# Splitting the last two rounds of gathered sums of a PEER feed-forward between VectorE and TensorE

## The chip, the cores and the metric

One Trainium2 chip, one core. The time of a kernel is the device time in microseconds (us), the median of several runs. Everything is float32.

## The reference, cut to what matters

The block has a mixing sub-layer and then a PEER feed-forward over 16384 experts. The change touches the end of the second one and the final norm. Of every token 128 experts are picked (8 heads, 16 each), and their `v` rows are summed with weights:

```python
def block(args):
    hx, ei, gi = args                       # 128 tokens, their 128 indices, their gates
    u_sel = expert_u[ei]
    act = jax.nn.gelu(jnp.einsum("tkd,td->tk", u_sel, hx), approximate=False) * gi
    return jnp.einsum("tk,tkd->td", act, expert_v[ei])
...
x = x + gt2[:, None, :] * peer_ffn(h, ...)  # 256 tokens x 2048 columns
return rms_norm(x, final_g)
```

## The kernel before

The 256 tokens are two tiles (t = 0 and 1) of 128 partitions. The 2048 output columns are two halves (i = 0 and 1). The low half of the expert sum is dense: a weight matrix of all 16384 experts (`WT`) multiplies the whole streamed table `v_lo` on TensorE, 128 blocks of 512 KB, into PSUM banks 0 to 3. The high half is gathered: for each of 128 selections j of a tile, GpSimd issues an indirect DMA that brings one row of `v_hi` for every token into one of eight slots (512 KB), and VectorE multiplies it with the token's weight and adds it to a sum in PSUM (`sums`). A gather into a slot is issued only after the row before it in that slot has been used. The first 16 selections of tile 0 are done on TensorE instead, as products with a diagonal matrix that holds the weights (`pv_sum`). At the end VectorE multiplies each of the four sums with `gt2` and adds it to x (`add_out`, two passes), ScalarE takes sums of squares and square roots, VectorE scales (`finish`), and four stores write the output.

Of the kernel before, what the change touches and what calls it, by code (L numbers as in the profile page):

```python
# [4 lines left out]
P = 128  # L5
D = 2048
SEQ = 256
NT = SEQ // P
KT = D // P
GW = 1024  # L10
# [9 lines left out]
NK = 128  # L20
NSEL = NH * TOPK
SLOT = 2048
NW = 8
# [27 lines left out]
def build(nc, x, ada_q, ada_w, weights_in, ws_t, w2, a2, g2, keys_t, peer_u, v_lo, v_hi,  # L51
          cols, mats, masks, vg, vb, og, lng, lnb, n2g, fg, out):
    f32, u32, u16, u8 = mybir.dt.float32, mybir.dt.uint32, mybir.dt.uint16, mybir.dt.uint8
    ALU, ACT, AX = mybir.AluOpType, mybir.ActivationFunctionType, mybir.AxisListType
    ds = bass.ds
    ctx = ExitStack()
    with ctx:
# [11 lines left out]
        ACC = sb("ACC", [P, 2 * SLOT])  # L69
# [7 lines left out]
        ST = sb("ST", [P, 64])  # L77
# [8 lines left out]
        ident, ones, blk = MAT[:, 0, :], MAT[:, 1, :], MAT[:, 2, :]  # L86
# [5 lines left out]
        x3 = XW[:, :].rearrange("p (t d) -> p t d", t=NT)  # L92
# [41 lines left out]
        gt2b, fgr = HT[:, 0:D], HT[:, D:2 * D]  # L134
# [16 lines left out]
        dots = M[:, 6400:6656].rearrange("p (t s) -> p t s", t=NT)  # L151
# [5 lines left out]
        vsum = [[PS[:, 4 * i + 2 * t:4 * i + 2 * t + 2, :].rearrange("p b n -> p (b n)") for i in range(2)] for t in range(NT)]  # L157
# [11 lines left out]
        S = {n: sem(n) for n in names}  # L169
# [3 lines left out]
        g_slot = [sem(f"g_slot{i}") for i in range(NW)]  # L173
        uslot = [slot(6), slot(7), slot(8), slot(9), slot(10), M[:, 0:D], M[:, D:2 * D], M[:, 2 * D:3 * D]]
        vslot = [PT[:, i * GW:(i + 1) * GW] for i in range(6)] + [ACC[:, 0:GW], ACC[:, GW:2 * GW]]
# [28 lines left out]
        Q0_LANDED = [16 * 7, 16 * 7, 16 * 6, 16 * 6]  # L204
        PM0 = 8
        prod = [PT[:, D:2 * D], PT[:, 2 * D:3 * D]]
        hrow = [PS[:, 4 * t:4 * t + 4, :].rearrange("p b n -> p (b n)") for t in range(NT)]
        def pooled(t, b):
            return t == 1 and b < 15 or t == 0 and b >= PM0
# [4 lines left out]
        USED_U = used_after(1, 15, 7)  # L214
        NPV = 16
# [107 lines left out]
        @block.gpsimd  # L323
        def _(pool):
            for n in range(4 * QU, (NB - 1) * KT):
                b, k = n // KT, n % KT
                pool.wait_ge(S["ada_used"], n - NA + 1)
                pool.wait_ge(S["w_used"], 10 + (n - 4 * QU) // 2)
                pool.dma_start(slot(NW + n % NA), ada_w[(b - 2) * KT + k, :, :])\  # L329
                    .then_inc(a_slot[n % NA], 16)  # L330
            pool.wait_ge(S["w_used"], 44)
            for i in range(2):
                nc.gpsimd.memset(HT[:, i * SLOT:(i + 1) * SLOT], 0.0).then_inc(S["kar_zero"], 1)
            pool.wait_ge(S["wkv_in"], 1)
            pool.wait_ge(S["vn_ready"], NT)
            for k in range(KT):
                if k >= 2:
                    pool.wait_ge(S["ada_used"], (NB - 1) * KT + gt2_before(k) + 1)
                pool.dma_start(slot(8 + GT2_SLOT[k]), ada_w[(NB - 3) * KT + k, :, :])\
                    .then_inc(S[f"ld_gt2_{GT2_SLOT[k]}"], 16)  # L340
            def multiply(t, b):
                n = pm_count(t, b)
                pool.wait_ge(g_slot[NW - 1], 16 * (16 * t + b + 1))
                if n >= 2:
                    pool.wait_ge(S["pm_sum"], n - 1)
                nc.gpsimd.tensor_tensor(prod[n % 2], uslot[NW - 1], h3[:, t, :], ALU.mult).then_inc(S["pm_used"], 1)  # L346
            for ps in range(4):
                t = ps % 2
                table, gslot = (peer_u, uslot) if ps < 2 else (v_hi, vslot)
                for j in range(NSEL):  # L350
                    b, sl = j // NW, j % NW
                    if ps < 2:
                        if j % 32 == 0:
                            pool.wait_ge(S[f"idx{t}_ready"], j // 16 + 2)
                        pt, pb = (t, b - 1) if b else (t - 1, 15)
                        if pt < 0:
                            if j >= 5:
                                pool.wait_ge(S["used"], NW)
                        elif sl == NW - 1 and pooled(pt, pb):
                            multiply(pt, pb)  # L360
                            pool.wait_ge(S["pm_used"], pm_count(pt, pb) + 1)
                        else:
                            pool.wait_ge(S["used"], NW + used_after(pt, pb, sl))
                    elif ps == 2 and j < NW:
                        pool.wait_ge(S["sm_in"], NT)
                        pool.wait_ge(S["pm_sum"], pm_count(1, 14) + 1)
                        pool.wait_ge(S["used"], NW + used_after(1, 15, j))
                    elif ps == 2 and j < NW + NPV:
                        pool.wait_ge(S["vs_used"], j + 1 - NW)
                    else:  # L370
                        pool.wait_ge(S["used"], USED_U + NSEL * (ps - 2) + j + 1 - NPV)
                    pool.indirect_dma_start(  # L372
                        gslot[sl], None, table,
                        bass.IndirectOffsetOnAxis(ap=eidx[:, t, j:j + 1], axis=0),
                    ).then_inc(g_slot[sl], 16)
        @block.tensor
        def _(pe):
            mm, tr = nc.tensor.matmul, nc.tensor.transpose
# [32 lines left out]
            for q in range(4):  # L411
                pe.wait_ge(S["ada_acc"], q + 1)
                for b in range(2):
                    for j in range(4 * q, 4 * q + 4):
                        last = mm(PS[:, 6, b * KT + j:b * KT + j + 1], acc[b][:, j * P:(j + 1) * P], ones[:, 0:1],
                                  start=True, stop=True)
# [385 lines left out]
            for i1 in range(NK):  # L802
                pe.wait_ge(w_slot[i1 % 4], landed(i1 % 4, "v", i1))
                for t in range(NT):
                    for i in range(2):
                        last = mm(PS[:, 2 * t + i, :], WT[t][:, i1, :], vstream[i1 % 4][:, i * 512:(i + 1) * 512],  # L806
                                  start=(i1 == 0), stop=(i1 == NK - 1))
                last.then_inc(S["vs_used"], 1)
        @block.scalar
        def _(act):  # L810
            act_ = nc.scalar.activation
# [269 lines left out]
                one_hot_half(g)  # L1081
            wt_out(62)
            wt_out(63)
            for n, (t, i) in enumerate(((0, 1), (1, 1), (0, 0), (1, 0))):
                act.wait_ge(S["x_out"], n + 1)
                act_(vsum[t][i], x3[:, t, i * GW:(i + 1) * GW], ACT.Square, accum_out=ST[:, 28 + 2 * t + i:29 + 2 * t + i])\  # L1086
                    .then_inc(S["out_sumsq"], 1)
                if i == 0 and t == 1:
                    for tt in range(NT):
                        act.wait_ge(S["out_var"], tt + 1)  # L1090
                        act_(ST[:, 60 + 2 * tt:61 + 2 * tt], ST[:, 60 + 2 * tt:61 + 2 * tt], ACT.Sqrt).then_inc(S["out_std"], 1)
        @block.vector
        def _(dve):
            v = nc.vector
# [365 lines left out]
            def sums(t, i0, i1):  # L1460
                with dve.Fori(i0, i1) as i:
                    for s in range(NW):
                        dve.wait_ge(g_slot[s], i * 16 + 16 * (16 * (t + 2) + 1))
                        v.scalar_tensor_tensor(vsum[t][1], vslot[s], dots[:, t, ds(i * NW + s, 1)], vsum[t][1],  # L1464
                                               ALU.mult, ALU.add).then_inc(S["used"], 1)
                        dve.wait_ge(S["used"], i * NW + (NW + USED_U - NPV + 128 * t + s + 1))
# [19 lines left out]
            def add_out(t, i):  # L1486
                cs = slice(i * GW, (i + 1) * GW)
                own(v.tensor_tensor(vsum[t][i], vsum[t][i], gt2b[:, cs], ALU.mult))
                own(v.tensor_tensor(x3[:, t, cs], x3[:, t, cs], vsum[t][i], ALU.add), S["x_out"])  # L1489
            def finish(t):  # L1490
                var, rstd = ST[:, 60 + 2 * t:61 + 2 * t], ST[:, 61 + 2 * t:62 + 2 * t]
                dve.wait_ge(S["out_std"], t + 1)
                own(v.reciprocal(rstd, var))
                for i in range(2):
                    cs = slice(i * GW, (i + 1) * GW)
                    own.post(v.scalar_tensor_tensor(h3[:, t, cs], x3[:, t, cs], rstd, fgr[:, cs], ALU.mult, ALU.mult),
                        S["out_ready"])
# [57 lines left out]
            sums(0, 2, 16)  # L1555
            dve.wait_ge(S["ld_fin"], 32)
            add_out(0, 1)
            sums(1, 0, 16)
            add_out(1, 1)
            dve.wait_ge(S["vs_used"], NPV + NK)  # L1560
            for t in range(NT):
                add_out(t, 0)
            for t in range(NT):
                dve.wait_ge(S["out_sumsq"], 3 + t)
                var = ST[:, 60 + 2 * t:61 + 2 * t]
                own(v.tensor_tensor(var, ST[:, 28 + 2 * t:29 + 2 * t], ST[:, 29 + 2 * t:30 + 2 * t], ALU.add))
                mean_eps(var, var, D, 1e-6, S["out_var"])
            for t in range(NT):
                finish(t)
_COLS = [("c", 16), ("ada_b", 96), ("norm1_g", 16), ("rwkv_mu", 27), ("rwkv_w0", 8), ("rwkv_a0", 8),  # L1570
         ("rwkv_kk", 8), ("rwkv_ka", 8), ("rwkv_rk", 8), ("gmlp_bs", 8)]

# [51 lines left out]
```

## Time and profile before

| what | value |
|---|---|
| time, median of 3 runs (lowest to highest) | 2072.79 us (2069.86 to 2083.16) |
| the profiled execution's own time | 2084.07 us |
| its span | 2082.0 us |
| TensorE busy, share of the span | 1420.6 us, 68% |
| VectorE busy | 1485.0 us, 71% |
| ScalarE busy | 432.6 us, 21% |
| GpSimd busy | 675.9 us, 32% |
| gathered rows of `v_hi` on VectorE (line 1464), x240 | 232.0 + 77.4 us busy |
| last dense product on TensorE (line 806) ends at | 2038.6 us |

Times inside the kernel are us from the span's start. The chain of waits is followed back from the last instruction: over the whole span it lies 32% on VectorE, 32% on DMA and 23% on TensorE. The profiled execution was slower than the median run, so differences inside it are to be taken off the median, not off its span.

### The profile page before, as it was taken

Reading aid. Unit: us, or ns where it says so; the run is one execution under the profiler, and the core shown is the slowest. Engines: PE = TensorE matmul, PEld = TensorE weight load, DVE = VectorE, ACT = ScalarE, POOL = GpSimd, SP = SyncE. Lnnn points to the kernel's source line nnn. Section 1 sums busy time; section 2 is a strip of 40 time slices with the busy share of each in tenths; the row PEclk is TensorE's granted clock in tenths of the full one; section 3 lists DMA queues with packets and bytes.
Section 4 is the critical chain, followed back from the end, with each engine's and each line's share of the span. In section 5 each row is a group of like instructions: output and inputs, shape, how many; then the busy total and the mean of one; then the engine's idle time right before and its main releaser. Section 6 shows DMA issues by size and latency. Waiting matters only on the chain.

```text
span 2082.0 us, 15000 instructions
## 1 busy us (share of the span) xinstructions
PE 1420.6 (68%) x5046; PEld 824.4 (40%) x5046; DVE 1485.0 (71%) x1816; ACT 432.6 (21%) x910; POOL 675.9 (32%) x605
## 2 busy tenths in 40 slices
PE   2899997989999998990000011211269999999991
PEld 2444544479888544440000011211245444444440
DVE  5745578767462225579998999999778665666667
ACT  2000111412121011011010155676755000000000
POOL 0001110010000002337565565566633444444442
PEclk8999996989898999995555555555579999999996
DMA  9999993023223555999999999999976999999996
GB/s 395 422 396 411 401 401 130 1 91 122 81 82 142 236 214 210 422 375 385 346 367 422 422 422 386 420 402 411 421 283 232 413 413 414 412 413 413 413 413 242
DMA packets 122021, 676.56 MB, mean 325 GB/s; under 512 B 13568, under 2 KB 13888, under 8 KB 65248
## 3 DMA queue, kind: packets, MB, share of 16 engines
q0 software_dynamic: 82944, 469.80, 56.3%
q1 hardware_dynamic: 38912, 205.84, 24.6%
q8 instruction: 40, 0.66, 0.1%
q14 instruction: 29, 0.24, 0.0%
q10 hardware_dynamic: 96, 0.03, 0.0%
HBM read 673.49 MB, written 2.13 MB: 324 GB/s over the span
## 4 chain that ended last, share of the span: by engine, by line
DVE 32%; DMA 32%; PE 23%; issue 8%; POOL 2%; ACT 2%; DVEq 0%; SPq 0%; POOLq 0%; ACTq 0%
DVE RING L1458 16%; DMA ACC<-in_v_hi,RING 9%; DMA RING<-in_peer_u,RING 9%; DMA PT<-in_v_hi,RING 9%; PE PS L646 5%; DVE PS L1464 4%; PE PS L386 3%; DMA RING<-in_ada_q 3%; PE PS L427 2%; PE PS L636 2%; PE PS L629 2%; DMA RING<-in_ada_w 2%; PE PS L773 1%; PE PS L607 1%; PE PS L796 1%
## 5 line engine op out<-in xcount | busy, mean ns | idle before, releaser
L372 POOL DMA_INDIRECT RING<-in_peer_u,RING x256 | 291.3, 1138 | 503.5 <-DVE RING L1458 256.1
L806 PE MATMUL PS<-H,RING 128*128 128x512 f32 x1024 | 441.7, 594 | 3.8 <-DMA H<-in_v_lo 3.1
L1458 DVE SCALAR_TENSOR_TENSOR RING<-RING,PS 128x2048 f32<-128x2048 f32 x169 | 379.3, 2284 | 24.0 <-DMA RING<-in_peer_u,RING 22.0
L1464 DVE SCALAR_TENSOR_TENSOR PS<-PT,RING,PS 128x1024 f32<-128x1024 f32 x180 | 232.0, 1289 | 119.1 <-DMA PT<-in_v_hi,RING 112.7
L386 PE MATMUL PS<-RING 128*128 128x512 f32 (+1 forms) x704 | 298.5, 584 | 0.4 <-ACT MODT L865 0.4
L806 PEld LDWEIGHTS PS<-H,RING 128*128 128x128 f32 x1024 | 195.0, 191 | 249.8 <-issue 245.1
L796 PE MATMUL PS<-ACC 128*128 128x128 f32 x512 | 99.0, 359 | 233.4 <-ACT ACC L1039 229.8
L372 POOL DMA_INDIRECT PT<-in_v_hi,RING x192 | 180.9, 942 | 228.2 <-DVE PS L1464 186.8
L386 PEld LDWEIGHTS PS<-RING 128*128 128x128 f32 x704 | 134.8, 193 | 156.1 <-issue 151.8
L796 PEld LDWEIGHTS PS<-ACC 128*128 128x128 f32 x512 | 88.2, 260 | 250.4 <-ACT ACC L1039 239.2
L780 PE MATMUL PS<-MAT,PT 128*128 128x128 f32 x2 | 0.9, 447 | 251.5 <-DVEq L1469 251.5
L1458 DVE SCALAR_TENSOR_TENSOR RING<-RING,H 128x2048 f32<-128x2048 f32 x64 | 144.3, 2290 | 37.3 <-DMA RING<-in_peer_u,RING 36.2
L1113 DVE SCALAR_TENSOR_TENSOR ACC<-RING,COL,ACC 128x2048 f32<-128x2048 f32 x45 | 105.8, 2352 | 62.1 <-DMA RING<-in_ada_w 61.7
L329 POOL DMA_DIRECT2D RING<-in_ada_w x48 | 26.6, 555 | 296.7 <-PE PS L427 141.4
L646 PE MATMUL PS<-RING 128*128 128x512 f32 x256 | 115.3, 609 | 0.7 <-ACT RING L934 0.7
L1464 DVE SCALAR_TENSOR_TENSOR PS<-ACC,RING,PS 128x1024 f32<-128x1024 f32 x60 | 77.4, 1289 | 40.0 <-DMA ACC<-in_v_hi,RING 38.2
L346 POOL TENSOR_TENSOR PT<-RING,H 128x2048 f32<-128x2048 f32 x23 | 104.1, 4527 | 0.6
L1086 ACT ACTIVATE PS<-XW 128x1024 f32<-128x1024 f32 x4 | 4.1, 1028 | 473.6 <-DVE XW L1489 473.6
L780 PEld LDWEIGHTS PS<-MAT,PT 128*128 128x128 f32 x2 | 0.4, 205 | 251.8 <-DVEq L1469 251.8
L427 PE MATMUL PS<-RING 128*128 128x512 f32 x192 | 89.5, 629 | 9.1 <-DVE RING L1156 9.1
L1009 ACT ACTIVATE PT<-PT 128x2048 f32<-128x2048 f32 x23 | 43.9, 1909 | 235.7 <-POOL PT L346 235.7
L372 POOL DMA_INDIRECT ACC<-in_v_hi,RING x64 | 60.7, 949 | 70.4 <-DVE PS L1464 55.9
(285 smaller groups left out, 1876.4 us busy)
## 6 DMA issues: line engine op xcount, KB each, us to landing
RING<-in_weights_in SPq DMA_DIRECT2D x79, 1024.0 KB, 10.8
RING<-in_ada_w POOLq DMA_DIRECT2D x64, 1024.0 KB, 8.5
H<-in_v_lo SPq DMA_DIRECT2D x128, 512.0 KB, 6.7
RING<-in_ada_q SPq DMA_DIRECT2D x32, 1024.0 KB, 17.1
XW<-in_x SPq DMA_DIRECT2D x2, 2048.0 KB, 8.6
RING<-mod_rows SPq DMA_DIRECT2D x4, 1024.0 KB, 10.7
RING<-in_peer_u,RING POOLq DMA_INDIRECT x256, 12.6
PT<-in_v_hi,RING POOLq DMA_INDIRECT x192, 14.1
```

What stands on the lines that cost most here:

```text
L346: nc.gpsimd.tensor_tensor(prod[n % 2], uslot[NW - 1], h3[:, t, :], ALU.mult).then_inc(S["pm_used"], 1)
L372: pool.indirect_dma_start(gslot[sl], None, table, bass.IndirectOffsetOnAxis(ap=eidx[:, t, j:j + 1], axis=0),).then_inc(g_slot[sl], 16)
L386: last = mm(PS[:, bank + t, 0:width], ht3[:, kt, t * P:(t + 1) * P], w[:, k, :], start=(kt == 0), stop=(kt == KT - 1))
L427: last = mm(PS[:, 2 * g + t, :], ht3[:, kt, t * P:(t + 1) * P], w[:, k, :], start=(kt == 0), stop=(kt == KT - 1))
L629: mm(PS[:, 2 + g, (pos % 4) * P:(pos % 4 + 1) * P], Yi[n % 2][:, pos, :], Q[:, l, pos, :], start=True, stop=True)
L646: last = mm(PS[:, 4 * t + g, :], ht3[:, 4 * kq + k, t * P:(t + 1) * P], w[:, k, :], start=(first and k == 0), stop=(last_ and k == 3))
L796: last = mm(PS[:, g % 2, k * P:(k + 1) * P], RL[:, g % 2, 0, k, :], RL[:, g % 2, 1, k, :], start=True, stop=True)
L806: last = mm(PS[:, 2 * t + i, :], WT[t][:, i1, :], vstream[i1 % 4][:, i * 512:(i + 1) * 512], start=(i1 == 0), stop=(i1 == NK - 1))
L1009: act_(prod[n % 2], prod[n % 2], ACT.Copy, accum_out=dots[:, t, b * NW + NW - 1:b * NW + NW])\
L1113: v.scalar_tensor_tensor(a, w, ck, a, ALU.mult, ALU.add).then_inc(S["ada_used"], 1)
L1458: v.scalar_tensor_tensor(uslot[sl], uslot[sl], 1.0, hrow[t] if in_psum else h3[:, t, :], ALU.mult, ALU.mult, accum_out=dots[:, t, j:j + 1] ...
L1464: v.scalar_tensor_tensor(vsum[t][1], vslot[s], dots[:, t, ds(i * NW + s, 1)], vsum[t][1], ALU.mult, ALU.add).then_inc(S["used"], 1)
```

## The change

Of selections 112 to 127 of tile 1 (rounds b = 14 and 15 of eight slots), those in slots 4 to 7 are taken from VectorE. ScalarE makes a diagonal matrix for each of the eight, TensorE multiplies it with the gathered rows, after the dense sum, into the two banks that held tile 0's high half (already added to x by then). GpSimd waits for TensorE's count in those slots. VectorE adds the dense halves of both tiles between its four rows of round 14 and its four of round 15, and adds tile 1's high half in two parts, its own and TensorE's. The variance and the finish of tile 0 now come before those of tile 1.

```diff
+        EB, ES = 14, 4
+        ends = [(b, s) for b in range(EB, 16) for s in range(ES, NW)]
+        end_diag = [ACC[:, 2048 + n * P:2048 + (n + 1) * P] for n in range(len(ends))]
...
+                    elif ps == 3 and b > EB and sl >= ES:
+                        pool.wait_ge(S["vs_used"], NPV + NK + ends.index((b - 1, sl)) + 1)
+                    elif ps == 3 and b > EB:
+                        pool.wait_ge(S["used"], NW + USED_U - NPV + NSEL + EB * NW + sl + 1)
...
+            pe.wait_ge(S["diag_ready"], NPV + len(ends))
+            pe.wait_ge(S["out_sumsq"], 1)
+            for n, (b, s) in enumerate(ends):
+                pe.wait_ge(g_slot[s], 16 * (3 * 16 + b + 1))
+                for i in range(2):
+                    last = mm(vsum[0][1][:, i * 512:(i + 1) * 512], end_diag[n], vslot[s][:, i * 512:(i + 1) * 512],
+                              start=(n == 0), stop=(n == len(ends) - 1))
+                last.then_inc(S["vs_used"], 1)
...
-            for n, (t, i) in enumerate(((0, 1), (1, 1), (0, 0), (1, 0))):
+            act.wait_ge(S["wt_ps"], 64)
+            for n, (b, s) in enumerate(ends):
+                j = b * NW + s
+                act_(end_diag[n], ident, ACT.Copy, scale=dots[:, 1, j:j + 1]).then_inc(S["diag_ready"], 1)
+            for n, (t, i) in enumerate(((0, 1), (0, 0), (1, 0), (1, 1))):
...
-                if i == 0 and t == 1:
-                    for tt in range(NT):
-                        act.wait_ge(S["out_var"], tt + 1)
-                        act_(ST[:, 60 + 2 * tt:61 + 2 * tt], ST[:, 60 + 2 * tt:61 + 2 * tt], ACT.Sqrt).then_inc(S["out_std"], 1)
+                if n in (1, 3):
+                    act.wait_ge(S["out_var"], t + 1)
+                    act_(ST[:, 60 + 2 * t:61 + 2 * t], ST[:, 60 + 2 * t:61 + 2 * t], ACT.Sqrt).then_inc(S["out_std"], 1)
...
-            sums(1, 0, 16)
-            add_out(1, 1)
-            dve.wait_ge(S["vs_used"], NPV + NK)
-            for t in range(NT):
-                add_out(t, 0)
-            for t in range(NT):
-                dve.wait_ge(S["out_sumsq"], 3 + t)
+            sums(1, 0, EB)
+            def variance(t):
+                dve.wait_ge(S["out_sumsq"], 2 * t + 2)
                 var = ST[:, 60 + 2 * t:61 + 2 * t]
...
-            for t in range(NT):
-                finish(t)
+            for b in range(EB, 16):
+                if b == 15:
+                    dve.wait_ge(S["vs_used"], NPV + NK)
+                    add_out(0, 0)
+                    add_out(1, 0)
+                for s in range(ES):
+                    dve.wait_ge(g_slot[s], 16 * (3 * 16 + b + 1))
+                    v.scalar_tensor_tensor(vsum[1][1], vslot[s], dots[:, 1, b * NW + s:b * NW + s + 1], vsum[1][1],
+                                           ALU.mult, ALU.add).then_inc(S["used"], 1)
+                    dve.wait_ge(S["used"], NW + USED_U - NPV + NSEL + EB * NW + (b - EB) * ES + s + 1)
+            variance(0)
+            hi = slice(GW, 2 * GW)
+            own(v.tensor_tensor(vsum[1][1], vsum[1][1], gt2b[:, hi], ALU.mult))
+            own(v.tensor_tensor(x3[:, 1, hi], x3[:, 1, hi], vsum[1][1], ALU.add))
+            dve.wait_ge(S["vs_used"], NPV + NK + len(ends))
+            own(v.tensor_tensor(vsum[0][1], vsum[0][1], gt2b[:, hi], ALU.mult))
+            own(v.tensor_tensor(x3[:, 1, hi], x3[:, 1, hi], vsum[0][1], ALU.add), S["x_out"])
+            finish(0)
+            variance(1)
+            finish(1)
```

## Rows read from the trace of the kernel before

**Rows 1.** Timeline of VectorE, 2020 to 2082 us: start us, us, instructions [idle before]

```profile
2039.58 8.46 DVE L1464 SCALAR_TENSOR_TENSOR PS<-PT,RING,PS 128x1024 f32<-128x1024 f32 x6 [0.65 <-DVE PS L1464]
...
2063.26 1.23 DVE L1488 TENSOR_TENSOR PS<-PS,RING 128x1024 f32<-128x1024 f32 x1 [0.21 <-DVE PS L1464]
2064.53 1.22 DVE L1489 TENSOR_TENSOR XW<-XW,PS 128x1024 f32<-128x1024 f32 x1
...
2072.08 0.16 DVE L1566 TENSOR_TENSOR ST<-ST 128x1 f32<-128x1 f32 x1 [0.90 <-ACT PS L1086]
...
2073.59 0.16 DVE L1493 RECIPROCAL ST<-ST 128x1 f32<-128x1 f32 x1 [1.17 <-ACT ST L1091]
```

**Rows 2.** DMA view, 2034 to 2062 us: busy tenths in 40 slices; issues by line

```profile
DMA  9999999999999999999999999999997100000000
...
PT<-in_v_hi,RING POOLq DMA_INDIRECT x9, 6.7
```

**Rows 3.** Costliest groups of the page: TensorE's dense products

```profile
L806 PE MATMUL PS<-H,RING 128*128 128x512 f32 x1024 | 441.7, 594 | 3.8 <-DMA H<-in_v_lo 3.1
```

## The prediction

> Through most of the gathered sums the DMA engines set the pace, but not at the very end: from 2039.58 us VectorE takes a row every 1.43 us with no wait for DMA (six in 8.46 us), and its first closing add starts at 2063.26 us [rows 1], while the DMA engines fall idle at about 2055.7 us (31 of 40 slices of 0.7 us) [rows 2]. So the end is VectorE's queue, and everything before round 14 stays.
>
> Eight rows leave VectorE. Rounds 14 and 15 took 23.7 us with their loop steps; eight rows take 8 x 1.43 = 11.4 us, so about 12.2 us go [rows 1]. Tile 1's high half now needs two more passes, 1.23 + 1.22 us with gaps 2.5 us more. Before, VectorE idled 0.90 + 1.17 us for ScalarE's last square and square root; tile 0's finish now covers most of that, about 1.5 us [rows 1]. Sum: 12.2 - 2.5 + 1.5 = 11.2 us less.
>
> TensorE's part should be hidden. Two products of 594 ns make 1.2 us a row, about as fast as rows land, and the last lands near 2055.7 us [rows 2, 3], so TensorE ends near 2057 us. VectorE would end its last row near 2056.1 us (2039.58, eight rows of 1.43, four passes of 1.26) and its first two passes near 2058.9 us [rows 1]. Gathers for slots 4 to 7 now wait for TensorE, but 6.7 us from issue to landing is some five rows of queue [rows 2], so the DMA engines stay fed.
>
> Strongest way to the other side: TensorE runs slower after the dense sum, lets those slots go late, the gathers drain and the last lands some 12 us later, which gives back all of it and ends near 2074 us.
>
> I predict 2061.6 us, with a range of 2054 to 2070 us. Chances: faster by over 1% 0.04, within 1% 0.94, slower by over 1% 0.02.

## The result and the profile after

The changed kernel takes 2070.57 us (median of 7 runs, 2065.1 to 2075.95). The kernel before, run beside it and counted with its first three runs, takes 2082.4 us (median of 7, 2069.86 to 2085.06). The ratio is 0.9945, 95% interval 0.9921 to 0.997: faster by 0.55%, about 11.5 us. The profiled execution of the changed kernel took 2075.37 us, its span is 2073.4 us.

In the profiles the comparison is made inside the program. "The stretch" below is the time from VectorE's first row of round 14 of tile 1 to the end of the span. It holds nearly all that the change touches, and nothing of what the two kernels do the same way before it. It was 2082.0 - 2039.58 = 42.4 us before [rows 1] and 2073.4 - 2040.41 = 33.0 us after: 9.4 us less. That row is "the marker" below.

The page of the changed kernel, its head and the row that answers to [rows 3]:

```profile
span 2073.4 us, 15023 instructions
...
PE 1437.9 (69%) x5078; PEld 833.2 (40%) x5078; DVE 1477.4 (71%) x1810; ACT 434.8 (21%) x918; POOL 673.0 (32%) x605
...
L813 PE MATMUL PS<-H,RING 128*128 128x512 f32 x1024 | 441.7, 595 | 3.9 <-DMA H<-in_v_lo 3.2
```

The timeline of VectorE in the changed kernel, 2015 to 2074 us (start us, us, instructions, idle before), answers to [rows 1]:

```profile
2040.41 5.27 DVE L1589 SCALAR_TENSOR_TENSOR PS<-PT,RING,PS 128x1024 f32<-128x1024 f32 x4 [0.22 <-DVE PS L1482]
...
2050.75 5.26 DVE L1589 SCALAR_TENSOR_TENSOR PS<-PT,RING,PS 128x1024 f32<-128x1024 f32 x4
...
2057.70 1.22 DVE L1595 TENSOR_TENSOR XW<-XW,PS 128x1024 f32<-128x1024 f32 x1
2061.74 1.23 DVE L1597 TENSOR_TENSOR PS<-PS,RING 128x1024 f32<-128x1024 f32 x1 [2.82 <-PE PS L821]
...
2067.53 0.16 DVE L1511 RECIPROCAL ST<-ST 128x1 f32<-128x1 f32 x1 [0.34 <-ACT ST L1109]
```

VectorE is ready for TensorE's part at 2058.92 us and then stands idle for 2.82 us, the new wait of this kernel. The wait for ScalarE's square root has shrunk to 0.34 us. The same stretch on TensorE, which did nothing there before (its last dense product ended at 2038.6 us):

```profile
2014.67 25.91 PE L813 MATMUL PS<-H,RING 128*128 128x512 f32 x60
2044.55 5.23 PE L821 MATMUL PS<-PT,ACC 128*128 128x512 f32 x8 [3.96 <-DMA PT<-in_v_hi,RING]
2049.61 3.60 PE L821 MATMUL PS<-ACC 128*128 128x512 f32 x8
2054.49 3.70 PE L821 MATMUL PS<-PT,ACC 128*128 128x512 f32 x8 [1.28 <-DMA PT<-in_v_hi,RING]
2058.03 3.60 PE L821 MATMUL PS<-ACC 128*128 128x512 f32 x8
```

Each line with L821 is two gathered rows, and has eight records. So a row is four records, and not the two products of the source. A record is 0.59 us long, and the next one starts 0.43 us after it: eight take 7 x 0.43 + 0.59 = 3.60 us, and a row takes 4 x 0.43 = 1.72 us. The first two rows took 5.2 us, as the granted clock fell to the lower of its two levels while TensorE was idle. The windows view (us, busy, granted clock, DMA share, GB/s) shows it, 1.00 being 2.4 GHz and 0.50 being 1.2 GHz:

```profile
2040.00:2044.50 4.50, 0.59 (x2) 0.98 1.03 412
2044.50:2047.00 2.50, 2.46 (x3) 0.50 1.02 418
2047.00:2050.00 3.00, 3.00 (x7) 0.88 1.02 412
```

GpSimd issues the gather for TensorE's fifth row, the first of round 15, when TensorE has used the first row of that slot:

```profile
2048.34 0.94 POOL L379 DMA_INDIRECT PT<-in_v_hi,RING  x1 [1.46 <-PE PS L821]
```

The chain of waits of the changed kernel (start us, us, what) now ends in this gather, TensorE's last four rows and VectorE's passes behind them:

```profile
2048.34 6.12 DMA PT<-in_v_hi,RING
...
2054.49 7.15 PE PS L821 x16
```

The DMA view that answers to [rows 2], again for 2034 to 2062 us, shows the engines busy until about 34 of 40 slices of 0.7 us, 2057.5 us, and the last of the eight gathers still on their way when VectorE had done its rows:

```profile
DMA  9999999999999999999999999989999984000000
...
PT<-in_v_hi,RING POOLq DMA_INDIRECT x9, 7.4
```

### The profile page after: what moved, and what is told of

Same layout as the page of the kernel before. It is cut to its first block, busy times and chain, and to the rows that moved or that the text cites. A ratio compares the mean times of both kernels' runs of the same rounds, so it can differ in the third digit from the quotient of the medians.

```text
span 2073.4 us, 15023 instructions
## 1 busy us (share of the span) xinstructions
PE 1437.9 (69%) x5078; PEld 833.2 (40%) x5078; DVE 1477.4 (71%) x1810; ACT 434.8 (21%) x918; POOL 673.0 (32%) x605
## 4 chain that ended last, share of the span: by engine, by line
DMA 33%; DVE 31%; PE 25%; issue 7%; POOL 2%; ACT 2%; DVEq 0%; SPq 0%; POOLq 0%
DVE RING L1476 16%; DMA PT<-in_v_hi,RING 10%; DMA ACC<-in_v_hi,RING 9%; DMA RING<-in_peer_u,RING 9%; PE PS L653 5%; PE PS L393 4%; DMA RING<-in_ada_q 3%; DVE PS L1482 2%; DMA RING<-in_ada_w 2%; PE PS L434 2%; PE PS L643 2%; PE PS L636 2%; PE PS L780 1%; PE PS L614 1%; PE PS L803 1%
## 5 line engine op out<-in xcount | busy, mean ns | idle before, releaser
L813 PE MATMUL PS<-H,RING 128*128 128x512 f32 x1024 | 441.7, 595 | 3.9 <-DMA H<-in_v_lo 3.2
L1482 DVE SCALAR_TENSOR_TENSOR PS<-PT,RING,PS 128x1024 f32<-128x1024 f32 x168 | 216.6, 1289 | 118.1 <-DMA PT<-in_v_hi,RING 113.0
L1482 DVE SCALAR_TENSOR_TENSOR PS<-ACC,RING,PS 128x1024 f32<-128x1024 f32 x56 | 72.2, 1289 | 36.9 <-DMA ACC<-in_v_hi,RING 35.9
## 6 DMA issues: line engine op xcount, KB each, us to landing
RING<-in_peer_u,RING POOLq DMA_INDIRECT x256, 12.6
PT<-in_v_hi,RING POOLq DMA_INDIRECT x192, 14.1
```

## The experiments

Every run is compared by the stretch in its profile, since the differences to be told apart are 1 to 5 us and the medians of one kernel's runs are known only to some 5 us. Each kernel has one profile, so how much the stretch itself scatters was not measured. VectorE's rows and passes take the same time in all of them; TensorE's first two rows, the same code each time, took 5.23, 6.23 and 6.58 us in the three kernels where the clock had fallen before them. The kernel before took 2080.16 us (median of 31 runs) beside the first four, and 2080.28 us (median of 19) beside the last two.

### Rows written out, nothing else

```diff
-            sums(1, 0, 16)
+            sums(1, 0, 14)
+            for b in range(14, 16):
+                for s in range(NW):
+                    dve.wait_ge(g_slot[s], 16 * (3 * 16 + b + 1))
+                    v.scalar_tensor_tensor(vsum[1][1], vslot[s], dots[:, 1, b * NW + s:b * NW + s + 1], vsum[1][1],
+                                           ALU.mult, ALU.add).then_inc(S["used"], 1)
+                    dve.wait_ge(S["used"], NW + USED_U - NPV + NSEL + b * NW + s + 1)
```

> The kernel before, with rounds 14 and 15 of tile 1 written out row by row on VectorE instead of run in the loop; nothing else. Measure: the stretch from the first row of round 14 to the end of the span, 42.4 us before and 33.0 us with the whole change. In the changed kernel written-out rows follow each other every 1.32 us, in the loop every 1.43 us, and each round of the loop costs about 0.9 us more. If that pace belongs to the written-out form, 16 rows take 21.1 us in place of 23.5 us and the stretch is about 40.0 us (2.4 us less), which is a quarter of the gain with no row moved. Rival (the gain is all from rows moved to TensorE): the stretch stays at 42.4 us.

Measured: 2079.71 us (median of 10), ratio 1.0003 (0.9978 to 1.0027). The stretch is 2064.2 - 2024.25 = 39.95 us, 2.5 us less than before. VectorE's timeline in this kernel:

```profile
2024.25 7.91 DVE L1562 SCALAR_TENSOR_TENSOR PS<-PT,RING,PS 128x1024 f32<-128x1024 f32 x6 [0.22 <-DVE PS L1464]
2032.20 2.62 DVE L1562 SCALAR_TENSOR_TENSOR PS<-ACC,RING,PS 128x1024 f32<-128x1024 f32 x2
2034.85 7.91 DVE L1562 SCALAR_TENSOR_TENSOR PS<-PT,RING,PS 128x1024 f32<-128x1024 f32 x6
```

Six rows take 7.91 us here and 8.46 us in the loop [rows 1], and round 15 follows round 14 with no step between. So the first theory holds to 0.1 us and 2.5 of the 9.4 us need no row moved; 0.12% of the whole is too little for the medians to show. This profiled execution also reached round 14 some 15 us sooner than that of before, and the kernel's median is no better for it: that is scatter, and it is why only the stretch is compared.

### The new order, all rows on VectorE

The split is taken out of the changed kernel; the order of the closing work stays.

```diff
-        EB, ES = 14, 4
+        EB, ES = 14, 8
...
-            pe.wait_ge(S["diag_ready"], NPV + len(ends))
-            pe.wait_ge(S["out_sumsq"], 1)
...
-            own(v.tensor_tensor(x3[:, 1, hi], x3[:, 1, hi], vsum[1][1], ALU.add))
-            dve.wait_ge(S["vs_used"], NPV + NK + len(ends))
-            own(v.tensor_tensor(vsum[0][1], vsum[0][1], gt2b[:, hi], ALU.mult))
-            own(v.tensor_tensor(x3[:, 1, hi], x3[:, 1, hi], vsum[0][1], ALU.add), S["x_out"])
+            own(v.tensor_tensor(x3[:, 1, hi], x3[:, 1, hi], vsum[1][1], ALU.add), S["x_out"])
```

> The changed kernel with all sixteen rows back on VectorE (written out), the dense adds still between the rounds, tile 0's variance and finish still first, one pair of passes for tile 1's high half, no product on TensorE after the dense sum. Theory (most of the gain is the rows moved): 16 rows 21.1 us, four dense passes 5.0, variance 0.4, two passes 2.5, then 9.2 us to the end as in the changed kernel: the stretch from round 14's first row is 38.2 us, 4.2 us less than before and 5.2 us more than the whole change. Rival (the order of the closing work does it, rows moved to TensorE are given back in waits for it): within 1.5 us of the whole change, 33 to 34.5 us.

Measured: 2078.15 us (median of 10), ratio 0.9984 (0.9961 to 1.0006). The stretch is 2076.0 - 2037.71 = 38.29 us. VectorE's timeline:

```profile
2037.71 7.92 DVE L1587 SCALAR_TENSOR_TENSOR PS<-PT,RING,PS 128x1024 f32<-128x1024 f32 x6 [0.22 <-DVE PS L1480]
...
2053.35 7.92 DVE L1587 SCALAR_TENSOR_TENSOR PS<-PT,RING,PS 128x1024 f32<-128x1024 f32 x6
2061.30 2.62 DVE L1587 SCALAR_TENSOR_TENSOR PS<-ACC,RING,PS 128x1024 f32<-128x1024 f32 x2
...
2070.13 0.16 DVE L1509 RECIPROCAL ST<-ST 128x1 f32<-128x1 f32 x1 [0.34 <-ACT ST L1107]
```

The first theory holds to 0.1 us here too, and the rival (33 to 34.5 us) falls. The order is worth 39.95 - 38.29 = 1.7 us (ScalarE's squares and roots are covered), and moving eight rows is worth 38.29 - 32.99 = 5.3 us. The interval of the ratio includes 1, while that of every kernel with the split is clear of it.

### The dense adds behind the rows

```diff
-                if b == 15:
-                    dve.wait_ge(S["vs_used"], NPV + NK)
-                    add_out(0, 0)
-                    add_out(1, 0)
...
+            dve.wait_ge(S["vs_used"], NPV + NK)
+            add_out(0, 0)
+            add_out(1, 0)
             variance(0)
```

> The changed kernel with the four dense passes moved from between the rounds to behind VectorE's last row; everything else as in the change. Theory (TensorE ends last: it ended 21.2 us after round 14's first row, and VectorE stood 2.82 us before it): VectorE's rows of round 15 then wait for their gathers until about 14 us, the adds end at about 18.7, the first two passes at about 21.2, and the stretch stays at 33.0 us, at most 33.5. Rival (VectorE's queue sets the end, as the prediction has it, so that 5.0 us of passes placed behind the rows are paid in full once the wait of 2.8 us is used up): 35.2 us or more.

Measured: 2071.92 us (median of 10), ratio 0.9949 (0.993 to 0.9968). The stretch is 2075.3 - 2041.47 = 33.83 us. VectorE's timeline:

```profile
2041.47 5.26 DVE L1585 SCALAR_TENSOR_TENSOR PS<-PT,RING,PS 128x1024 f32<-128x1024 f32 x4 [0.22 <-DVE PS L1482]
2050.40 5.26 DVE L1585 SCALAR_TENSOR_TENSOR PS<-PT,RING,PS 128x1024 f32<-128x1024 f32 x4 [3.66 <-DMA PT<-in_v_hi,RING]
...
2063.64 1.23 DVE L1596 TENSOR_TENSOR PS<-PS,RING 128x1024 f32<-128x1024 f32 x1
```

The result lies 0.3 us over the bound that was given and 1.4 us below the rival, so neither was met. With the passes placed last, VectorE waits 3.66 us for round 15's gathers, and its wait for TensorE (2.82 us in the changed kernel) is gone. 5.0 us of passes were moved, and 4.2 of them fall into time in which VectorE would have waited anyway. TensorE ended at 2062.8 us, 21.3 us after round 14's first row, as in the changed kernel (21.2).

### Buffers of their own for TensorE's last gathers

The four gathers of round 15 that TensorE uses go into the dense stream's buffers, so they don't wait for TensorE's rows of round 14. (Semaphores that the program has done with count their landings.)

```diff
-                        pool.wait_ge(S["vs_used"], NPV + NK + ends.index((b - 1, sl)) + 1)
+                        pool.wait_ge(S["vs_used"], NPV + NK)
...
-                        gslot[sl], None, table,
+                        vstream[sl - ES] if ps == 3 and b > EB and sl >= ES else gslot[sl], None, table,
...
```

> The changed kernel with the four gathers of round 15 that TensorE uses going into four buffers of the dense stream, free since the dense sum ended, so that GpSimd doesn't wait for TensorE's rows of round 14 before it issues them. Theory (TensorE is short of speed, 1.72 us a row at the full clock and 3.4 us for its first row at the half clock; rows of round 14 end 12.7 us after round 14's first row): the fifth row can begin only 1.3 us earlier than the 14.1 us of the changed kernel, so TensorE ends about 1.2 us earlier, VectorE's wait of 2.82 us falls to about 1.6, the stretch to about 31.8 us. Rival (the wait of the gathers for TensorE's release is what makes it late): VectorE's wait goes to zero and the stretch to 30.2 us.

Measured: 2068.09 us (median of 10), ratio 0.9952 (0.9927 to 0.9977). The stretch is 2068.7 - 2035.65 = 33.05 us, and VectorE's wait is 2.89 us: nothing gained, which neither theory had. VectorE's marker, the issue of the first of the four gathers, and TensorE's timeline:

```profile
2035.65 5.26 DVE L1590 SCALAR_TENSOR_TENSOR PS<-PT,RING,PS 128x1024 f32<-128x1024 f32 x4 [0.22 <-DVE PS L1483]
2042.43 0.94 POOL L380 DMA_INDIRECT H<-in_v_hi,RING  x1 [0.30 <-issue]
2039.80 6.58 PE L822 MATMUL PS<-PT,ACC 128*128 128x512 f32 x8 [4.30 <-DMA PT<-in_v_hi,RING]
2046.22 3.60 PE L822 MATMUL PS<-ACC 128*128 128x512 f32 x8
2049.81 7.13 PE L822 MATMUL PS<-H,ACC 128*128 128x512 f32 x16
```

The first gather of the four went out 6.8 us after the marker (2042.43 - 2035.65), 1.1 us sooner than the changed kernel's 7.9 us (2048.34 - 2040.41), and the wait for it ahead of the fifth row is gone. But the half clock lasted longer (6.58 us for two rows in place of 5.23), and that took the place of it. This run alone can't tell whether the clock or the landing is behind the 2.8 us.

### TensorE kept busy ahead of its rows

```diff
+            for n in range(4):
+                mm(vsum[0][1][:, 0:512], end_diag[n], fgr[:, 0:512], start=True, stop=True)
             for n, (b, s) in enumerate(ends):
```

> The changed kernel with four extra products (eight records of TensorE, 3.4 us at the full clock) between the dense sum and the first gathered row, their result overwritten by the first row's product. Only TensorE's idle stretch of 3.96 us before the gathered rows is filled. Theory (the half clock after that idle stretch makes rows of round 14 late, and through their slots the gathers of round 15): round 14's four rows take 6.9 us in place of 8.7, end about 11.1 us after round 14's first row on VectorE, the gathers behind them go out up to 1.5 us earlier, VectorE's wait for TensorE falls from 2.82 to about 1.4 us, and the stretch from round 14's first row to the end is about 31.6 us. Rival (the clock of these few products doesn't matter, the landing of the gathers paces them): wait and stretch within 0.3 us of 2.8 and 33.0 us.

Measured: 2068.42 us (median of 10), ratio 0.9941 (0.9919 to 0.9962). The stretch is 2074.0 - 2039.59 = 34.4 us, and VectorE waits 4.24 us. VectorE's marker, the issue of the gather for TensorE's fifth row, TensorE's timeline, and the windows view of its clock:

```profile
2039.59 5.26 DVE L1591 SCALAR_TENSOR_TENSOR PS<-PT,RING,PS 128x1024 f32<-128x1024 f32 x4 [0.22 <-DVE PS L1484]
2046.36 0.94 POOL L379 DMA_INDIRECT PT<-in_v_hi,RING  x1 [0.30 <-issue]
2043.62 3.70 PE L823 MATMUL PS<-PT,ACC 128*128 128x512 f32 x8 [0.39 <-DMA PT<-in_v_hi,RING]
2047.16 3.60 PE L823 MATMUL PS<-ACC 128*128 128x512 f32 x8
2053.69 5.11 PE L823 MATMUL PS<-PT,ACC 128*128 128x512 f32 x8 [2.93 <-DMA PT<-in_v_hi,RING]
2058.63 3.60 PE L823 MATMUL PS<-ACC 128*128 128x512 f32 x8
```

```profile
2043.60:2050.70 7.10, 7.07 (x16) 1.00 1.02 414
2050.80:2053.60 2.80, 0.00 (x0) 0.92 0.99 399
2053.70:2056.50 2.80, 2.80 (x4) 0.50 0.81 326
```

My theory falls on the part that mattered. Round 14's rows ran at the full clock and ended 11.2 us after the marker in place of 12.8, as expected, and the gather for the fifth row went out at 2046.36 us, 6.8 us after round 14's first row. It landed no sooner: the fifth row began 14.1 us after round 14's first row, in this kernel as in the changed one. TensorE only waited longer (2.93 in place of 1.28 us), and its clock fell in that gap. So 1.4 us of the stretch were lost, not gained. The rival had the landing right and the number wrong: it said 33.0 us within 0.3, and left out that the clock could fall in the longer gap. The medians don't resolve this loss (ratio 0.9941 here, 0.9945 for the changed kernel).

### Both at once

The two edits above together.

> The kernel with the four separate buffers for TensorE's last gathers, and the four extra products that fill TensorE's idle stretch as well. With the buffers alone TensorE ran from its first row to its last with no wait for a gather (32 records in 17.2 us) and VectorE still waited 2.89 us. Theory (what is left is TensorE's own pace, 1.72 us a row at the full clock, 3.4 us at the half clock): 32 records take 13.8 us, TensorE ends about 18.0 us after round 14's first row, before VectorE's first two closing passes end at 18.5 us; the wait is under 0.3 us and the stretch about 30.2 us. Rival (landing of the last gathers paces TensorE once it is fast): TensorE ends after 19 us, the wait stays over 1 us and the stretch over 31 us.

Measured: 2072.18 us (median of 10), ratio 0.9964 (0.9945 to 0.9983). The stretch is 2058.0 - 2025.11 = 32.9 us. VectorE's marker, the issue of the gather for TensorE's fifth row, TensorE's timeline, its clock in the last wait, and VectorE's wait:

```profile
2025.11 5.26 DVE L1592 SCALAR_TENSOR_TENSOR PS<-PT,RING,PS 128x1024 f32<-128x1024 f32 x4 [0.22 <-DVE PS L1485]
2031.89 0.94 POOL L380 DMA_INDIRECT H<-in_v_hi,RING  x1 [0.30 <-issue]
2029.03 3.70 PE L824 MATMUL PS<-PT,ACC 128*128 128x512 f32 x8 [0.84 <-DMA PT<-in_v_hi,RING]
2032.57 3.60 PE L824 MATMUL PS<-ACC 128*128 128x512 f32 x8
2039.15 7.13 PE L824 MATMUL PS<-H,ACC 128*128 128x512 f32 x16 [2.99 <-DMA H<-in_v_hi,RING]
```

```profile
2036.20:2039.10 2.90, 0.00 (x0) 1.00 1.03 411
```

```profile
2046.39 1.23 DVE L1600 TENSOR_TENSOR PS<-PS,RING 128x1024 f32<-128x1024 f32 x1 [2.77 <-PE PS L824]
```

The rival holds: with the release taken away and the clock at 1.00 throughout, TensorE still gets its fifth row 14.0 us after round 14's first row and then needs 7.13 us for four rows. The DMA engines were busy without a break until then (share 1.03 at 411 GB/s from 2036.2 to 2039.1 us), so what the gather for the fifth row waits for is the DMA engines' bandwidth, not its own issue.

## Why the range missed and the change was sized nearly right

The main cause of the measured outcome: 0.55% faster, about 11.5 us by the medians and 9.4 us in the profiles, above all because VectorE's queue was last at the end of the kernel and eight of its sixteen last rows went to an idle TensorE. "The end stretch" is the time from the marker, VectorE's first row of the last two rounds of gathered rows, to the end of the span: 42.4 us before and 33.0 us after. With all rows back on VectorE and the rest of the change kept, it was 5.3 us longer than with the split, and the kernel took 0.9984 of the time before (0.9961 to 1.0006). The other 4.1 us need no row moved: 2.5 us came from writing VectorE's last rows out in place of the loop, 1.7 us from the new order of the closing work. Point by point:

- **What bounded the end was right.** The prediction had VectorE taking a row every 1.43 us with the DMA engines about to fall idle, and priced the change as rows off VectorE's queue. That is what the runs show: moving eight of the rows shortened the end stretch by 5.3 us.
- **The absolute time was wrong, and this put the result outside the range.** The prediction took 11.2 us off 2072.79 us, the median of three runs, and gave 2061.6 us with 2054 to 2070. The measured time is 2070.57 us. The saving was within 0.6 us of the difference of the medians (11.8 us); the base, the first term of the sum, was 9.6 us too low. More runs of the same kernel gave 2082.4 us (7 runs), 2080.16 us (31) and 2080.28 us (19). The three runs known beforehand were 2069.86, 2072.79 and 2083.16 us, and the profiled one took 2084.07 us: a median of three with such a spread can't carry a range of 8 us to either side. The spread arises in large part long before the change. In the eight profiles the marker lay anywhere from 2024.25 to 2041.47 us. Between the kernel before and the one with rows only written out it differed by 15.3 us, and 12.6 us of that was there already at VectorE's first gathered dot product (823.4 and 810.8 us), in code that the two share. What makes the spread stays open.
- **That the saving fits so well is in part luck.** 11.2 us was forecast and 9.4 us traced in the end stretch: 2.8 us of wait were missing from the sum, and shorter rows (0.9 us) and the new order (0.2 us) made up for some of it. The medians' interval, 6 to 16 us, would have fitted either.
- **TensorE's part was mis-sized, and not hidden.** The prediction said two products of 594 ns, 1.2 us a row, about as fast as rows land, and so an end near 2057 us, 17.4 us after the marker. It took 1.72 us a row and ended at 2061.6 us, 21.2 us after the marker. VectorE was ready 18.5 us after it (19.3 was forecast) and stood 2.82 us. At 1.2 us a row TensorE would have ended about 18.9 us after the marker (an estimate: 14.1 us until its fifth row, as traced, and four rows), and almost all of the wait would have been gone. The 594 ns are the length of one record, and a row is four records, 0.43 us apart at the granted clock of 1.00. The page of before held this: 1024 records for the 512 products that the dense loop issues, and 441.7 us busy for them, 0.43 us each. The Trainium skill, page "FP8 and Floating Point Precision", section "TensorE Precision Notes", says that true FP32 is four passes through the array. The trace agrees: 1.72 us for 1024 columns at 2.4 GHz are 4.0 cycles a column.
- **The gathers stayed fed, nearly as said, and that is why no early release helps.** The DMA engines fell idle about 17 us after the marker, and about 16 us after it in the kernel before. The fifth of TensorE's rows begins 14.1 us after the marker in the changed kernel. It began at 14.1 us with TensorE kept busy ahead of its rows, and at 14.0 us with separate buffers for its last four gathers as well, though in both the gather went out 1.1 us sooner. From there four rows at 1.72 us are 6.9 us, 7.15 us as traced, and 14.08 + 7.15 = 21.2 us is TensorE's end. The wait of 2.8 us is thus DMA bandwidth up to the fifth row and TensorE's pace after it. The half clock of TensorE's first two rows, behind 3.96 us of idle time, was my own first explanation. It is not what made the end late: with the clock at 1.00 in all eight rows the first rows were faster and TensorE's end, 21.2 us after the marker, was no earlier. It costs something where it falls in the gap before the fifth row: with TensorE kept busy ahead of its rows and nothing else changed, it fell there, and the end stretch was 1.4 us longer.
- **The rival had one step of two.** It had TensorE slow enough for the gathers to drain and 12 us to be given back. TensorE was late, and gave back 2.8 us. The gathers did not drain: between the rounds the DMA engines were still 0.98 busy (2050.0 to 2053.2 us).
- **A gain that wasn't in the sum.** Written-out rows take 1.32 us and not 1.43 us, and have no loop step between the rounds: with nothing else changed the end stretch was 2.5 us shorter. The prediction counted the loop steps and kept 1.43 us for the rows that stay, so 8 x 0.11 = 0.9 us was missing.
- **The covered square roots: about right.** 1.5 us was forecast; the new order of the closing work alone, with no row moved, shortened the end stretch by 1.7 us.
- **The adds between the rows cost almost nothing,** because they fill a wait for gathers. With the four passes behind the rows, VectorE waited 3.66 us for a gather and the end stretch grew by 0.8 us only, of the 5.0 us that were moved.

The account of the end stretch: written-out rows 2.5 us, order 1.7 us, eight rows off VectorE 8 x 1.32 = 10.6 us, less 2.5 us for two more passes and 2.8 us of wait. That is 9.5 us, and 9.4 us was traced. The 11.5 us of the medians has an interval of 6 to 16 us, so the two agree; no run here resolves the other 2 us.

What stays open: whether TensorE would do better with slots 0 to 3, whose gathers land first, than with slots 4 to 7, and whether six rows balance better than eight. Neither was tried.

## What to carry to other kernels

Forecast a change of half a per cent as a difference, and give the absolute time the spread of the kernel's own runs; compare profiles from a marker that both share, not from their start. Before work is priced on an engine, count its records against the source's statements: here one float32 product was two records. And take the distance between records, not their length: four at 0.43 us make 1.72 us, where two at 0.594 us had been counted. Where a shared bandwidth paces the last items, issuing them sooner gives nothing, and a consumer slower than they land pays the difference on every one of them. Work that an engine does while it would wait for such an item is nearly free.

## What the runs showed of the hardware

- VectorE's rows (128 x 1024 float32, each waiting for the one before) start 1.43 us apart in the loop and 1.32 us apart written out, with the same busy time of 1.29 us.
- TensorE's granted clock fell to 0.50 in an idle gap of 3.96 us in the changed kernel. In a gap of 2.93 us it fell too, in the kernel with extra products ahead of TensorE's rows. It stayed at 1.00 in a gap of 2.99 us, in the kernel that also had separate buffers, and in one of 1.28 us. An idle gap of the same length had both outcomes, so the cost of such a gap (1.4 us on two rows in one kernel) can't be counted on either way.
- With the DMA engines busy throughout (share 1.03 at 411 GB/s), the 512 KB gather for TensorE's fifth row landed at the same time to 0.1 us (14.0 to 14.1 us after the marker) whether it was issued 6.8 or 7.9 us after it.
